# Last transposes of each expert moved inside a down product, the last expert written out, its additions moved to VectorE

**Profile.** How to read it: one execution, slowest core, us unless ns; L and a number is a source line. 1 busy time by engine, 2 the same in 40 slices (tenths; PEclk the granted TensorE clock), 3 DMA queues, 4 the chain that set the end, 5 groups by cost and what they waited for, 6 DMA issues and landing times.

```text
span 1453.6 us, 20603 instructions
## 1 busy us (share of the span) xinstructions
PE 1401.4 (96%) x7529; PEld 1204.4 (83%) x7529; DVE 1157.7 (80%) x941; ACT 954.9 (66%) x830; POOL 97.1 (7%) x90
## 2 busy tenths in 40 slices
PE   6999999999998999999999999999999999999996
PEld 6997999999997788788788888878878878888775
DVE  5786455447776888888888888888888888888987
ACT  5475343445644677777777777777777777777665
POOL 2021000000000100000000000000000000003700
PEclk9999999999999999999999999999999999999999
DMA  9734655665216899999999999999999999999992
GB/s 280 238 123 146 203 174 176 200 194 163 106 42 234 291 338 396 389 394 370 365 391 385 346 395 380 377 365 390 379 354 394 380 345 394 381 371 378 389 367 96
DMA packets 210930, 438.97 MB, mean 302 GB/s; under 512 B 10856, under 2 KB 58064, under 8 KB 210896
## 3 DMA queue, kind: packets, MB, share of 16 engines
q1 hardware_dynamic: 206304, 424.33, 80.7%
q0 software_dynamic: 4592, 14.18, 2.7%
HBM read 430.60 MB, written 7.87 MB: 302 GB/s over the span
## 4 chain that ended last, share of the span: by engine, by line
PE 86%; DVE 5%; ACT 5%; issue 3%; DMA 1%; SPq 0%; DVEq 0%; ACTq 0%
PE ps L1220 82%; DVE w_lo L800 2%; ACT w_hi L536 2%; PE ps L1526 1%; DMA raw<-in_w_in 1%; ACT xn L558 1%; DVE w_hi L1148 0%; DVE num_s L989 0%; DVE xn L807 0%; PE ps L1341 0%; PE ps L1473 0%; PE ps L1379 0%; PE ps L1351 0%; PE ps L1331 0%; PE ps L1402 0%
## 5 line engine op out<-in xcount | busy, mean ns | idle before, releaser
L800 DVE TENSOR_TENSOR w_lo<-raw,w_hi 128x2048 fp32r<-128x2048 f32 x399 | 921.8, 2314 | 161.1 <-ACT w_hi L536 160.2
L536 ACT CAST w_hi<-raw 128x2048 fp32r<-128x2048 f32 x399 | 763.3, 1916 | 215.6 <-PE ps L1220 210.6
L1220 PE MATMUL ps<-w_hi,u_hi 128*128 128x512 f32 (+1 forms) x1056 | 404.8, 383 | 6.1 <-DVE w_lo L800 5.0
L1220 PE MATMUL ps<-w_lo,u_hi 128*128 128x512 f32 (+1 forms) x1056 | 398.3, 377 | 0.0
L1220 PE MATMUL ps<-w_hi,u_lo 128*128 128x512 f32 (+1 forms) x1056 | 397.6, 377 | 0.0
L1220 PE MATMUL ps<-w_hi 128*128 128x512 f32 x1072 | 331.6, 390 | 9.9 <-DVE w_hi L1148 7.7
L1220 PEld LDWEIGHTS ps<-w_hi 128*128 128x128 f32 x1072 | 199.7, 188 | 53.1 <-DVE w_lo L800 11.4
L1220 PEld LDWEIGHTS ps<-w_hi,u_hi 128*128 128x128 f32 x1056 | 198.7, 188 | 45.0 <-DVE w_lo L800 9.4
L1220 PEld LDWEIGHTS ps<-w_lo,u_hi 128*128 128x128 f32 x1056 | 198.8, 188 | 37.6
L1220 PEld LDWEIGHTS ps<-w_hi,u_lo 128*128 128x128 f32 x1056 | 199.0, 188 | 34.9
L1220 PE MATMUL ps<-w_lo,w_hi 128*128 128x512 f32 x536 | 208.7, 389 | 0.0
(11 more groups left out here) (277 smaller groups left out, 792.5 us busy)
## 6 DMA issues: line engine op xcount, KB each, us to landing
raw<-in_moe_w_up SPq DMA_DIRECT2D x112, 1024.0 KB, 7.2
raw<-in_moe_w_gate SPq DMA_DIRECT2D x111, 1024.0 KB, 6.8
raw<-in_moe_w_down SPq DMA_DIRECT2D x111, 1024.0 KB, 6.3
raw<-in_w_in SPq DMA_DIRECT2D x24, 1024.0 KB, 8.7
raw<-in_ffn_w_gate SPq DMA_DIRECT2D x11, 1024.0 KB, 5.5
raw<-in_ffn_w_up SPq DMA_DIRECT2D x11, 1024.0 KB, 5.8
raw<-in_ffn_w_down SPq DMA_DIRECT2D x11, 1024.0 KB, 4.9
raw<-in_w_out SPq DMA_DIRECT2D x8, 1024.0 KB, 4.9
```

Source lines behind the costliest of these rows:

```text
L536: a.copy(w_hi[pair(n)][:, :], raw[raw_of(n)][:, :]).then_inc(hi_done, 1)
L800: v.tensor_tensor(w_lo[pair(n)][:, :], raw[raw_of(n)][:, :], w_hi[pair(n)][:, :].bitcast(F32), ALU.subtract).then_inc(lo_done, 1)
L1220: ins = T.matmul(out_ap, lhsT, rhs, start=first and n == 0, stop=final and n == PASSES - 1)
```

**Old kernel.**

| | before |
|---|---|
| runs | 1453.37, 1453.94, 1456.16 us |
| median | 1453.94 us |
| profiled execution, its own time | 1454.96 us |
| its span | 1453.6 us |
| TensorE matmul busy | 1401.4 us (96%) |
| VectorE busy | 1157.7 us (80%) |
| ScalarE busy | 954.9 us (66%) |
| GpSimd busy | 97.1 us (7%) |
| granted TensorE clock, mean | 0.997 |
| HBM traffic | 302 GB/s over the span |

**Computes.**

```python
def swiglu(x, w_gate, w_up, w_down):
    return (jax.nn.silu(x @ w_gate) * (x @ w_up)) @ w_down

def moe_swiglu(x, w_router, w_gate, w_up, w_down):
    t = x.reshape(B * S, D)
    logits = (t @ w_router).astype(jnp.float32)
    top_val, top_idx = lax.top_k(logits, TOP_K)           # TOP_K = 2
    top_w = jax.nn.softmax(top_val, axis=-1)
    gates = jnp.sum(jax.nn.one_hot(top_idx, N_EXPERTS) * top_w[..., None], axis=1)
    out = jnp.zeros((B * S, D), jnp.float32)
    for e in range(N_EXPERTS):
        out = out + gates[:, e:e + 1] * swiglu(t, w_gate[e], w_up[e], w_down[e])
    return out.reshape(B, S, D)

# layer 1:  h = h + moe_swiglu(rmsnorm(h, g), ...);  result: rmsnorm(h, norm_final_g)
```

**Modification.** For each item the fetched rows are transposed ahead of the second-last down product, and the last `hidden_T` stands between the two units of that product. Its result goes to the second half of `hid_hi` and `hid_lo`. ScalarE and VectorE take their parts in another order. The last item is written out behind the loop: it has no gather and no cast of a unit behind it. GpSimd only fetches the other experts' rows, into four buffers, and VectorE multiplies and adds each in one operation. The diff, cut to its core:

```diff
+        others = ((xn[:, 0, :], xn[:, 1, :]), (x_rows[:, :], v_tok[:, :]))
# SyncE
-            for a in range(1):
-                load(MOE1 + a, deep(moe_w_gate[0, 0])[:, 0:half, 0:BANK], half, (n_over + (E - 1)) * ITEM_UNITS)
# GpSimd
-            with pool.Fori(1, n_over + E) as j:
+            with pool.Fori(1, n_over + (E - 1)) as j:
+                store_rows(j)
                 rows_for(j + 1, ids_d[bass.ds((j + 1) * P, P), :])
-            pool.wait_ge(y_stored, (n_over + (E - 1)) * 32)
+            store_rows(n_over + (E - 1))
             pool.sem_inc(pool_seen, 1)
-            for c, w in ((0, gw1), (1, gw2)):
+            for c in range(2):
                 for t in range(TT):
-                    g.indirect_dma_start(xn[:, t, :], None, y_d,
+                    g.indirect_dma_start(others[c][t], None, y_d,
                                          bass.IndirectOffsetOnAxis(ap=where_u[:, 2 + c, t:t + 1], axis=0)
                                          ).then_inc(others_loaded, 16)
-                pool.wait_ge(others_loaded, 32 * (c + 1))
-                for t in range(TT):
-                    ins = g.tensor_scalar(xn[:, t, :], xn[:, t, :], w[:, t:t + 1], None, ALU.mult)
-                pool_own.after(pool, ins)
-                for t in range(TT):
-                    ins = g.tensor_tensor(resid[:, t, :], resid[:, t, :], xn[:, t, :], ALU.add)
-                pool_own.after(pool, ins)
-            pool.sem_inc(others_s, 1)
# ScalarE
-                with act.Fori(2, FB) as i:
-                    ...
-                    h(17, x6, t1)
-                hT(FB - 1)
-                gather_hi(j + 1)
-                h(42)
+                with act.Fori(2, FB - 1) as i:
+                    block(i, (i - 2) * 6, i - 2)
+                    h(17, (i - 2) * 6, i - 2)
+                block(FB - 1, (FB - 3) * 6, FB - 3)
+                if not final:
+                    gather_hi(j + 1)
+                hT(FB - 1, 1)
+                h(41)
+                if not final:
+                    h(42)
# VectorE
+            def add_other(c, t):
+                dve.wait_ge(others_loaded, 64)
+                return v.scalar_tensor_tensor(resid[:, t, :], others[c][t], (gw1, gw2)[c][:, t:t + 1], resid[:, t, :],
+                                              ALU.mult, ALU.add)
-                hT(FB - 1)
-                gather_lo(j + 1)
-                l_(42)
+                with dve.Fori(2, FB - 1) as i:
+                    block(i, (i - 2) * 6)
+                    l_(17, (i - 2) * 6)
+                if final:
+                    add_other(0, 0)
+                block(FB - 1, (FB - 3) * 6)
+                hT(FB - 1, 1)
+                if final:
+                    l_(41)
+                    own(add_other(0, 1))
+                    for t in range(TT):
+                        ins = add_other(1, t)
+                    own(ins)
+                else:
+                    gather_lo(j + 1, (0,))
+                    l_(41)
+                    l_(42)
+                    gather_lo(j + 1, (1,))
...
-            dve.wait_ge(others_s, 1)
# TensorE
                     for a in range(2):
+                        if a == 1 and between is not None:
+                            between()
                         ready(n + a, ju + extra)
-                        rows_product(n + a, lambda x_, r, t: hid_[x_][:, 0, (2 * a + r) * P:(2 * a + r + 1) * P], 3,
+                        rows_product(n + a, lambda x_, r, t: hid_[x_][:, half, (2 * a + r) * P:(2 * a + r + 1) * P], 3,
                                      first and a == 0, final and a == 1, tiles=1)
...
-                with pe.Fori(2, FB) as i:
-                    ...
-                hidden_T(FB - 1)
-                gather_rows(j + 1)
-                down_block(first + 40, FB - 1, final=True)
+                def block(i, x6, between=None):
+                    gate(first + 10, i, x6)
+                    hidden_T(i - 1)
+                    up(first + 12, i, x6)
+                    if between is not None and not last:
+                        gather_rows(j + 1)
+                    down_block(first + 14, i - 1, extra=x6, between=between)
+                with pe.Fori(2, FB - 1) as i:
+                    block(i, (i - 2) * 6)
+                block(FB - 1, (FB - 3) * 6, lambda: hidden_T(FB - 1))
+                down_block(first + 40, FB - 1, final=True, half=1)
 
             item(0, MOE0, 0)
-            with pe.Fori(1, n_over + E) as j:
+            with pe.Fori(1, n_over + (E - 1)) as j:
                 item(j, MOE1, (j - 1) * ITEM_UNITS)
+            item(n_over + (E - 1), MOE1, (n_over + (E - 2)) * ITEM_UNITS, True)
```

More of the change, by code:

```diff
@@ L275, in hybrid_kernel @@
         pool_seen = sem("pool_passed_wait")
-        y_out, y_stored, others_loaded, others_s = sem("y_copied"), sem("y_rows_stored"), sem("others_loaded"), sem("others_added")
+        y_out, y_stored, others_loaded = sem("y_copied"), sem("y_rows_stored"), sem("others_loaded")
         mhT_ps, msilu, mhid, mhT_hi, mhT_lo = (sem("moe_hT_ps"), sem("moe_silu"), sem("moe_hid"),
@@ L499, in _, with store_rows @@
             rows_for(1, ids_d[P:2 * P, :])
-            with pool.Fori(1, n_over + E) as j:
+            def store_rows(item):
                 for h in range(2):
[L502 to L505, removed]
+                    pool.wait_ge(y_out, item * 2 + (h - 1))
+                    pool.dma_start(y_d[bass.ds((item - 1) * P, P), h * BANK:(h + 1) * BANK], y_rows[h]).then_inc(y_stored, 16)
+                pool.wait_ge(gat_ps, (item + 1) * 2)
+                pool.wait_ge(y_stored, item * 32)
+            with pool.Fori(1, n_over + (E - 1)) as j:
+                store_rows(j)
                 rows_for(j + 1, ids_d[bass.ds((j + 1) * P, P), :])
-            pool.wait_ge(y_stored, (n_over + (E - 1)) * 32)
+            store_rows(n_over + (E - 1))
             pool.sem_inc(pool_seen, 1)
-            for c, w in ((0, gw1), (1, gw2)):
+            for c in range(2):
                 for t in range(TT):
-                    g.indirect_dma_start(xn[:, t, :], None, y_d,
+                    g.indirect_dma_start(others[c][t], None, y_d,
                                          bass.IndirectOffsetOnAxis(ap=where_u[:, 2 + c, t:t + 1], axis=0)
                                          ).then_inc(others_loaded, 16)
-                pool.wait_ge(others_loaded, 32 * (c + 1))
-                for t in range(TT):
-                    ins = g.tensor_scalar(xn[:, t, :], xn[:, t, :], w[:, t:t + 1], None, ALU.mult)
-                pool_own.after(pool, ins)
-                for t in range(TT):
-                    ins = g.tensor_tensor(resid[:, t, :], resid[:, t, :], xn[:, t, :], ALU.add)
-                pool_own.after(pool, ins)
-            pool.sem_inc(others_s, 1)
         @block.scalar
@@ L728, in _, with item @@
             act.sem_inc(msilu, 1)
-            def item(j, first, ju, jt):
+            def item(j, first, ju, jt, final=False):
                 def silu(n, k, extra=0):
@@ L735, in silu, with hT @@
                     a.activation(silu_s[:, 0, :], ps[:, 0, :], ACT.Silu).then_inc(msilu, 1)
-                def hT(k):
+                def hT(k, half=0):
                     act.wait_ge(mhT_ps, j * FB + k + 1)
-                    a.copy(hid_hi[:, 0, :], ps[:, 2, :]).then_inc(mhT_hi, 1)
+                    a.copy(hid_hi[:, half, :], ps[:, 2, :]).then_inc(mhT_hi, 1)
                 h = lambda n, extra=0, turns=0: hi(first + n, ju + extra, jt + turns)
@@ L764, in item, with block @@
                 h(11)
-                with act.Fori(2, FB) as i:
-                    x6, t1 = (i - 2) * 6, i - 2
+                def block(i, x6, t1):
                     h(12, x6, t1)
@@ L773, in item @@
                     h(16, x6, t1)
-                    h(17, x6, t1)
-                hT(FB - 1)
-                gather_hi(j + 1)
-                h(42)
+                with act.Fori(2, FB - 1) as i:
[8 more added lines that the diff above has]
+                    h(42)
             item(0, MOE0, 0, 0)
-            with act.Fori(1, n_over + E) as j:
+            with act.Fori(1, n_over + (E - 1)) as j:
                 item(j, MOE1, (j - 1) * ITEM_UNITS, (j - 1) * (ITEM_UNITS // RAW))
+            item(n_over + (E - 1), MOE1, (n_over + (E - 2)) * ITEM_UNITS, (n_over + (E - 2)) * (ITEM_UNITS // RAW), True)
             act.wait_ge(used, (n_over + (E - 1)) * ITEM_UNITS + MOE1)
@@ L1088, in _, with gather_lo @@
             n_over = dve.value_load(tab[0:1, TAB_N:TAB_N + 1], min_val=0, max_val=OVER_MAX)
-            def gather_lo(count):
-                for b in range(2):
+            def gather_lo(count, parts=(0, 1)):
+                for b in parts:
                     dve.wait_ge(g_hi, count * 2 + (b + 1))
@@ L1137, in _, with item @@
                 dve.sem_inc(done, 1)
-            def item(j, first, ju):
+            def add_other(c, t):
+                dve.wait_ge(others_loaded, 64)
```

(39 more changed lines are left out.)

**Outcome.** The edit saved 1.1% of the run time.

| | before | after |
|---|---|---|
| median | 1455.05 us (4 runs, 1453.37 to 1456.40) | 1439.47 us (4 runs, 1438.76 to 1440.38) |
| profiled execution, its own time | 1454.96 us | 1440.38 us |
| its span | 1453.6 us | 1438.8 us |
| TensorE matmul busy | 1401.4 us | 1399.6 us |
| VectorE busy | 1157.7 us | 1148.5 us |

The ratio of the runs is 0.9892, 95% interval 0.988 to 0.9904: 15.6 us less. (The median of before has one run more than in the table ahead of the prediction.)

What follows compares the result with a forecast made beforehand. The prediction took TensorE to bound the expert stage (busy 118.96 of 119.94 us in the last expert but one). Its terms, 7.2 + 0.9 + 6.2 - 1.1 = 13.2 us less, gave about 1441 us, range 1438 to 1447.

Steps and rivals of the forecast that it cites:

- The seams: Between items, before the last down product: TensorE's stop for the hidden block's split goes, 7.2 of 7.7 us over 8 experts.
- The VectorE lag at the seam: At the seam: VectorE's rest of the second gate unit perhaps 0.2 us late; 7.2 of the 7.7 us left.
- GpSimd's arithmetic: In the last expert, 126.17 us against 119.94: taking GpSimd's arithmetic away gives 6.2 us back.
- The additions on VectorE: Four at 1.28 us: one may stop TensorE 0.6 us in a block, three may hold the final split 0.5 us.
- The end: Last item: its useless gather goes, 0.9 us of TensorE; three late additions may hold the final split 0.5 us.

**Why the prediction was right, and where a term was mis-sized.**

The time was forecast at 1441 us, range 1438 to 1447, and came out at 1439.47 us, 15.6 us under the kernel before (ratio 0.9892, interval 0.988 to 0.9904). Two things made it faster. TensorE's stop between items is gone, 1.21 us in each of seven seams (a seam is the end of one expert's item and the start of the next), and with it an eighth stop at the end of the last item. And GpSimd no longer computes beside VectorE in the last expert, worth 6.2 us.

**The seams: mechanism right, size too small.** The prediction took 0.97 us for each of eight stops from TensorE's waits for the split of the hidden block, and left 7.2 of the 7.7 us, 0.90 a seam. Items had been 119.94 us apart and are 118.73 apart: 1.21 a seam, 8.5 us over seven. This is the term that was mis-sized. The wait in the profile counts from the modelled end of the last transpose, but the next matmul would have started before that end. Start to start, from the gather's eight transposes to the next product, it took 2.01 us before (1305.66 to 1307.67) and takes 0.79 now (1293.51 to 1294.30), 1.22 less. With the old order alone put back (written-out last item and additions on VectorE kept), items were 119.93 to 119.97 us apart again and the kernel took 1450.99 us.

**The VectorE lag at the seam: did not show.** The prediction charged the rest (low part) of the next expert's second gate unit with coming perhaps 0.2 us late, and took 0.5 us off in all for it. TensorE has no idle time from seam to seam (118.75 of 118.75 us busy). At the last seam VectorE finished that rest at 1308.00 us, and TensorE began to load the first weights of that unit at 1308.26, so it came 0.3 us early. The weight loads did wait for the rest behind it, that of the first up unit, 0.28 us once in each of the five items between 600 and 1306 us, but so they did in the kernel before. That the margin is thin is shown by a run with only the hidden transposes moved and the gather left behind the product: the stop went from the hidden block to the rest of the next item's first unit, and items were 119.40 us apart. So the hidden transposes' move inside the product gives 0.54 us, and the gather's move ahead of it, made on top, another 0.67; the gather's move alone was not run. The prediction said of the gather only that its transposes cost no more than before.

**GpSimd's arithmetic: right.** The forecast was 6.2 us, because the last expert took 126.17 us and the one before it 119.94. With the arithmetic given back to GpSimd and all else changed, the kernel took 1445.39 us, and its last expert lasted 6.3 us longer than the others (125.0 against 118.7, from the end of one last up product to the next). TensorE waited 4.7 us there for VectorE's weight rests, against 0.4 in the changed kernel. Four of VectorE's weight rests took 13.63 us there, where two took 4.62 once GpSimd was done. By the Trainium skill, "SBUF — State Buffer", section "SBUF: two separate sides", VectorE and GpSimd share a pair of ports, held by one of them for a whole instruction, and a VectorE operation with two SBUF inputs meets there any GpSimd operation that reads SBUF. The runs agree in that a rest (two SBUF inputs) took 2.28 us alone and up to 4.49 beside GpSimd; that it is this port and no other path, none of them tells apart.

**The additions on VectorE: charged 1.1 us, cost under 0.1.** Without the additions and fetches, and with the second pair of fetches merely delayed, the last expert's window was the same 121.45 us, with no idle time of TensorE, so the 1.28 us addition in it is free. The other three were done 0.47 us before the final split's input. From the last hidden transposes to the scatter it took 10.96 us with them and 10.89 without.

**A cost that was not in the sum: 0.7 us.** Four fetches of rows now follow each other, where there were two pairs some 26 us apart. Loads of 1 MB of weights landed in 11 to 13 us there (7.5 to 8.1 over the whole kernel), and the last expert is 0.7 us longer than the others; delaying the second pair took the 0.7 away. It is not a fixed price: with the same four fetches the last expert was 0.5 us longer than the others where the gather was left behind the product, and no longer at all where the old order had given each seam its stop back. These are single traces, and why the cost differs was not tested.

**The end: forecast 1.3 us less, measured 1.8.** The forecast is 0.9 for the transposes of the gather that nobody used and 0.9 for the eighth stop, less 0.5 for the additions. From the end of the last up product to the end of the span it took 27.7 us before and takes 25.9 now, although the profiled execution had the lower clock in the scatter. A run that kept the full clock there, with the last item as in the changed kernel, took 0.5 us less from the last hidden transposes on (22.6 against 23.1). The two gains of 0.9 don't add up from separate causes: with the last gather gone and the old order kept, TensorE's stop only grew from 0.98 to 1.85 us, and the next product started 2.45 us behind the last hidden transposes, as before. The gather's removal pays only because the stop that it helped to fill is gone too.

The profiled executions add up. The six expert items behind the first took 719.65 us before and 712.43 now, 7.2 less for six seams. The last item took 126.2 and 119.4, 6.7 less (1.2 for its seam, 6.2 for GpSimd, less 0.7 for the fetches). The end gave 1.8. That makes 15.7; the unchanged start was 1.0 us longer in the changed kernel's profiled execution, which gives the span's 14.8. The forecast sum was 13.2. Too little for the seams made most of the difference; the unneeded charge for the additions and the missing one for the fetches partly cancelled, which is luck.

**What to carry to other kernels.**

A stop of TensorE for a short chain over two other engines is filled by putting the transposes that start the chain inside a product that is already fed. The rest of the seam has to be moved with it, or the engines behind hand the stop on to the next weight unit; here that was over half of the gain (0.67 of 1.21 us a seam). Price such a stop by the starts of the matmuls around it, or by the distance of two items, not by the idle time in front of a matmul. Arithmetic on GpSimd beside a VectorE that feeds TensorE has VectorE's loss as its price: 28 us of it cost this kernel 6 us, and the same additions as four fused operations on VectorE cost under 0.1.

**What the runs showed of the hardware that was not expected.**

TensorE's granted clock fell behind a stop of about 2 us near the end of some executions and not of others. In the changed kernel TensorE stopped for 2.2 us ahead of the scatter, and the scatter's matmuls then ran at a granted clock of 0.50, that is 1.2 GHz, with starts 0.43 us apart; before, a stop of 2.1 us was followed by the full 2.4 GHz and starts 0.23 apart. Windows behind the stop, the changed kernel first, then the one before:

```profile
1424.40:1426.60 2.20, 0.09 (x1) 0.00 (x0) 1.64 (x3) 2.05 (x3) 0.00 (x0) 0.98 0.00 0
1426.60:1428.60 2.00, 1.96 (x5) 1.59 (x6) 0.70 (x1) 0.51 (x2) 0.00 (x0) 0.50 0.00 0
```

```profile
1441.60:1443.80 2.20, 2.11 (x8) 1.42 (x8) 1.31 (x2) 1.07 (x3) 0.00 (x0) 1.00 0.00 0
```

Of the seven profiled executions two fell to the lower clock in the scatter: the changed kernel and the one with the second pair of fetches delayed, both behind a stop of 2.15 us. Five did not. Three of them had stops of 2.07 to 2.08 us (the kernel before, arithmetic on GpSimd, no additions), but the other two had 2.15 as well (old order at the seams, gather behind the product). The one with the old order at the seams had its fall a few us earlier, in the last down product behind a stop of 1.9 us, and that cost 1.4 us. What decides between the executions no run here shows.
